# Means of the compressed caches: each half multiplied with the columns of the band that it touches

**Trace summary.** How to read it: one execution, slowest core, us unless ns; L and a number is a source line. 1 busy time by engine, 2 the same in 40 slices (tenths; PEclk the granted TensorE clock), 3 DMA queues, 4 the chain that set the end, 5 groups by cost and what they waited for, 6 DMA issues and landing times.

```text
span 1886.2 us, 32191 instructions
## 1 busy us (share of the span) xinstructions
PE 1784.0 (95%) x13639; PEld 1631.4 (86%) x13639; DVE 933.4 (49%) x1392; ACT 689.7 (37%) x1158; POOL 209.9 (11%) x198
## 2 busy tenths in 40 slices
PE   5998987899999999999999998899999999999996
PEld 4786555698977999999999998898969999999996
DVE  5894974447442644444312766646433644444223
ACT  2113754555234432222222428545244422222221
POOL 2451003221210000000000010113001000000000
PEclk9998999999999999999999999999999999999998
DMA  7897018745461122222222222536432222222221
GB/s 260 337 391 282 1 68 325 289 169 177 169 257 46 56 90 89 89 89 83 87 85 92 62 81 72 186 110 236 164 128 90 65 82 87 89 89 87 83 92 67
DMA packets 59656, 254.75 MB, mean 135 GB/s; under 512 B 10224, under 2 KB 10624, under 8 KB 45904
## 3 DMA queue, kind: packets, MB, share of 16 engines
q1 hardware_dynamic: 40320, 135.39, 21.9%
q0 software_dynamic: 14656, 109.53, 14.5%
q10 hardware_dynamic: 4576, 8.34, 1.2%
HBM read 244.89 MB, written 12.68 MB: 137 GB/s over the span
## 4 chain that ended last, share of the span: by engine, by line
PE 83%; DVE 9%; ACT 3%; DMA 3%; issue 1%; POOL 1%; SPq 0%; DVEq 0%; ACTq 0%; POOLq 0%
PE ps L1684 80%; PE ps L2018 2%; DMA mc<-in_cmpv,idx 1%; DVE small L1341 1%; DVE wring_r L1215 1%; ACT whi_r L723 1%; DVE work L1351 1%; DVE work L1170 1%; ACT work L923 1%; DMA big<-in_slck,idx 1%; DVE x L1175 1%; DVE mc L1645 1%; PE ps L1931 0%; DMA big<-in_mem 0%; DMA cst<-in_const 0%
## 5 line engine op out<-in xcount | busy, mean ns | idle before, releaser
L1684 PE MATMUL ps<-work_r,whi_r 128*128 128x272 f32 x4352 | 754.9, 290 | 17.7 <-DVE wring_r L1215 7.7
L1684 PEld LDWEIGHTS ps<-work_r,whi_r 128*128 128x128 f32 x4352 | 628.3, 189 | 28.8 <-issue 11.6
L723 ACT ACTIVATE whi_r<-wring 128x1024 fp32r<-128x1024 f32 (+1 forms) x232 | 242.4, 1045 | 783.6 <-PE ps L1684 782.4
L1684 PE MATMUL ps<-work_r,wring_r 128*128 128x272 f32 x2432 | 508.6, 290 | 0.0
L1215 DVE TENSOR_TENSOR wring_r<-wring,whi_r 128x1024 fp32r<-128x1024 f32 (+1 forms) x232 | 281.2, 1212 | 417.0 <-ACT whi_r L723 416.8
L1684 PEld LDWEIGHTS ps<-work_r,wring_r 128*128 128x128 f32 x2432 | 383.4, 190 | 0.0
L1684 PE MATMUL ps<-mc_r,whi_r 128*128 128x272 f32 x1216 | 246.4, 288 | 0.0
L598 POOL TENSOR_TENSOR sums<-sums 128x544 f32<-128x544 f32 (+1 forms) x60 | 83.9, 1399 | 1084.3 <-ACT sums L677 1082.8
L1684 PE MATMUL ps<-big_r,whi_r 128*128 128x272 f32 (+1 forms) x960 | 193.9, 287 | 0.0
L1684 PEld LDWEIGHTS ps<-mc_r,whi_r 128*128 128x128 f32 x1216 | 189.1, 188 | 0.2
L1684 PEld LDWEIGHTS ps<-big_r,whi_r 128*128 128x128 f32 x960 | 151.4, 189 | 0.6 <-DVE wring_r L1215 0.4
(11 more groups left out here) (314 smaller groups left out, 1983.6 us busy)
## 6 DMA issues: line engine op xcount, KB each, us to landing
wring<-w_ffn SPq DMA_DIRECT2D x88, 512.0 KB, 3.7
wring<-w_down SPq DMA_DIRECT2D x32, 512.0 KB, 3.6
mc<-in_memk POOLq DMA_DIRECT2D x12, 1024.0 KB, 9.3
wring<-w_w_out SPq DMA_DIRECT2D x16, 512.0 KB, 3.8
wring<-w_mk SPq DMA_DIRECT2D x16, 512.0 KB, 3.6
wring<-w_mv SPq DMA_DIRECT2D x16, 512.0 KB, 3.7
wring<-w_xq SPq DMA_DIRECT2D x16, 512.0 KB, 3.7
wring<-w_xo SPq DMA_DIRECT2D x16, 512.0 KB, 3.7
```

Source lines behind the costliest of these rows:

```text
L723: act.activation(dst, src, ACT.Copy).then_inc(S("w_hi"), 1)
L1684: return pe.matmul(out, lhsT, rhs, start=start, stop=stop, **kw)
```

**Starting point.**

| | us |
|---|---|
| measured time, median of 3 (1890.7 to 1891.56) | 1891.04 |
| span of the profiled execution | 1886.2 |
| TensorE matmul busy (share of span) | 1784.0 (95%) |
| VectorE busy | 933.4 (49%) |
| ScalarE busy | 689.7 (37%) |
| records of ps<-cst,big 128x256 (64, all in the first stage) | 17.5 |

**Computes.**

```python
CMP_BLOCK, CMP_STRIDE, CMP_RATIO = 32, 16, 2
def compress_kv(k, v, w_ck, w_cv):
    n_sub = -(-l // CMP_STRIDE)
    n_cmp = n_sub - CMP_RATIO + 1
    def block_means(x):
        xs = xs.reshape(b, n_sub, CMP_STRIDE, g, dh).sum(axis=2)
        acc = xs[:, :n_cmp]
        for r in range(1, CMP_RATIO):
            acc = acc + xs[:, r:r + n_cmp]
        return acc / CMP_BLOCK
    kc = jnp.einsum('bngd,gde->bnge', block_means(k), w_ck)
    vc = jnp.einsum('bngd,gde->bnge', block_means(v), w_cv)
```

**Patch.** The first half is multiplied with columns 0 to 127 of its band (128 columns), the second half with columns 126 to 255 (130 columns), in place of all 256 columns for each. The second matmul adds into the two columns that overlap.

```diff
                             pe.wait_ge(S("sub_ready"), n + 1)
-                            last = mm(ps[:, pa + kv, 0:NSUB], subs[:, n % 8, :], C("pair")[:, hh * NSUB:hh * NSUB + NSUB],
-                                      hh == 0, hh == 1)
+                            lo, hi = (0, P) if hh == 0 else (P - 2, NSUB)
+                            last = mm(ps[:, pa + kv, lo:hi], subs[:, n % 8, :], C("pair")[:, hh * NSUB + lo:hh * NSUB + hi],
+                                      hh == 0, hh == 1, skip_group_check=True)
```

**After the run.** Run time stayed within half a per cent, down by 0.34%.

The changed kernel took 1886.33 us (median of 8 runs, 1882.39 to 1889.63) against 1891.69 us of the kernel before in 8 runs beside it. The medians lie 5.4 us apart. The ratio of the two kernels is 0.9966, with a 95% interval of 0.9956 to 0.9976: 6.4 us faster (4.5 to 8.3). Timed again later, 11 runs against 21 of the kernel before, the ratio was 0.9985 (0.9976 to 0.9994): 2.8 us faster (1.1 to 4.5). Single runs of one kernel spread over up to 10 us (29 of the kernel before: 1886.3 to 1896.7), so an execution's span says little; what follows is read from the places that the change touches.

A forecast was written before the change was run, and what follows sets the result against it. From 79.68 us TensorE alone was taken to make up the chain of waits; before that, caches are waited for. The terms 0.2 + 3.4 + 1.8 = 5.4 us gave 1885.7 us, range 1883.5 to 1888.3 us.

The forecast's parts named there:

- The prediction's term for them: First stage, four groups of means that begin without idle time on TensorE's chain: 0.85 us each, 4 x 0.85 = 3.4 us.
- Tiles or weights that come late: Stretch of the four groups, DMA busy for 0.95: data now just in time may be waited for, costing 1 to 3 us.
- The first three groups: First stage up to 79.68 us, where caches are waited for: only about 0.2 us, one product, reaches the end.
- The eighth group: Group after a wait, at clock 0.50, taking 3.75 us, on the chain: halved, about 1.8 us won, at least 0.85.
- The prediction's condition: Eighth group: the 1.8 us holds if the clock stays down as long as before; 0.85 us at least.
- The low clock behind it: Around 169 us: some 10 us more of attention at half clock loses about 10 us, giving about 1895 us; slower: chance 0.03.

**Why the prediction was right about the time, and where its other terms were off.**

**The main cause.** The kernel is faster because four groups of means, those of caches 3 to 6, lie back to back with the projection on TensorE, which is the only engine on the chain there. Each group fell from 1.89 to 1.06 us, 3.3 us together. With these four alone narrowed the kernel was 3.6 us faster (1.7 to 5.3); with 1.73 us of extra products in each of them, 6.9 us in all, it was 6.6 us slower (4.2 to 9.1). The prediction's term for them was 4 x 0.85 = 3.4 us, and it was right. The size follows from the columns: at full clock a record of 256 columns starts 0.216 us after the one before it, one of 128 columns 0.11 us. The Trainium skill (FP8 and Floating Point Precision, TensorE Precision Notes) says that true FP32 takes four passes through the array. This case's trace agrees: each matmul shows as two records, and 0.216 us at 2.4 GHz is 518 cycles, about two passes of 256 columns in each record.

**Tiles or weights that come late: did not happen.** The prediction allowed 1 to 3 us for it, as DMA was busy for 0.95 of the stretch. After the change TensorE was busy for 74.13 of 74.13 us there, with DMA at 0.99.

**The first three groups: predicted 0.2 us won, in fact none or a loss.** The prediction saw rightly that they wait for VectorE's sums, so that a shorter group only makes a longer wait: with these three alone narrowed the time did not change (ratio 1.0000, 0.9991 to 1.0010), and in all eight traces (the kernel before, the whole change twice, five kernels with some groups narrow or longer) the projection chunk behind cache 2 starts 56.2 to 56.7 us after the first projection matmul. What it left out is that the wait can cost more than it takes up. With the three narrowed alone, the wait before the last pair of cache 2 was 2.46 us, against 1.67 in the kernel before, and the chunk behind it took 9.19 us instead of 7.50, part of it at a granted clock of 0.50. All three traces in which these groups were narrow (the whole change twice, this kernel) have one such low stretch of 3.4 us in this part, behind waits of 2.32 (after one of 0.71 in the same group), 2.88 and 2.46 us; the five traces in which they were wide have none, and their waits there were 1.2 to 1.8 us. Not every longer wait did it: one of 2.25 us in the same kernel, before the last pair of cache 1, was followed by full clock. The Trainium skill (TensorE: Matmul & The Clock Gate, What's actually happening) says that the clock is set by how busy the array has lately been; the traces agree in direction. That the longer wait is the cause is not shown by itself, as no run lengthened the wait alone.

The low stretch makes the chunk 1.7 us longer; what the kernel pays depends on where it lies. In the second trace of the whole change, and with the first three groups narrowed alone, it lies behind cache 2, and the 1.7 us stay: from that chunk to the prompt preparation it is 77.96 us where the first trace of the whole change has 76.27, and 81.29 with the three alone where the kernel before has 79.59. In the first trace it lies behind cache 1, took the place of the wait of 1.67 us before the last pair of cache 2, and cost nothing: the chunk behind cache 2 started 56.19 us after the first projection matmul, as in the kernel before. With caches 3 to 7 narrow and the first three left wide, the kernel was 4.5 us faster (2.8 to 6.4), beside 2.8 (1.1 to 4.5) for the whole change; the medians differ by 1.8 us, the size of that stretch, but the intervals overlap, so that the loss is shown in the traces and not in the time.

**The eighth group: predicted 1.8 us, in the first trace 0.6.** The group itself fell from 3.75 to 2.06 us at the low clock, as predicted. But the pooling product right behind it then lay in the low clock for longer, so the twelve records of both fell from 5.28 to 3.89 us, 1.39 us less. The prediction's condition, a clock that stays down as long as before, did not hold either: around the group it was at 0.50 for 10.2 us in the first trace of the changed kernel and for 6.8 us before, and from the prompt preparation's products to the transposes ahead of the attention only 0.6 us were left (21.56 to 20.94). In the second trace the low stretch was 6.8 us again, and 1.4 us were left (20.15). The shorter group did not lengthen it: the clock fell 4 us ahead of the group. With this group alone narrowed it was 10.2 us as well, though up to the group the kernel is the one before, and with the group wide it was 6.8 us in two traces and 10.2 in two. As a change of its own the eighth group can't be seen in the time: narrowed alone the ratio was 1.0004 (0.9994 to 1.0014), at most 1.1 us faster. Together with the four middle groups the time fell by 4.5 us against 3.6 for the four, which fits a share of it and proves none.

**The low clock behind it.** The fear was that shorter work would hold TensorE at half clock for some 10 us longer, and that this would cost about 10 us. The kernel before has 10.2 us at clock 0.50 in the attention behind the eighth group (180.7 to 190.9 us). With all eight groups narrow there were 0 us in one trace and 3.4 in the other, with five narrow 6.8. In the traces with only the four middle groups, only the eighth, only the first three or longer middle groups it stayed at 10.2. The price was mis-sized too: without these 10.2 us the first trace of the changed kernel won 2.2 us, not 10. The transposes ahead of the attention start at 178.19 us where they started at 181.37, 3.2 us earlier, and a group of twenty value products in the attention at 256.00 where it started at 261.41, 5.4 us earlier. Why it shrinks in some kernels, and whether it does so in most executions, stays open: there is one trace of each of the other kernels and two of the whole change. Nor did all of it reach the end in these two executions: their spans differ by 1.7 us only, and their mean granted clock is 0.984 in both.

**The sum.** Counted from the first projection matmul, the first trace of the changed kernel reaches the prompt preparation 3.3 us earlier than the kernel before, the transposes 3.9 and the value products 6.2 us earlier. These are the four groups' 3.3, 0.6 around the eighth group and 2.2 for the missing low clock. The second trace has 1.4, 2.8 and 4.9 us: 1.7 us and the 0.3 by which its chunk behind cache 2 starts later are lost ahead of the prompt preparation. Measured were 6.4 us (4.5 to 8.3) and, in the second timing, 2.8 us (1.1 to 4.5). The forecast of 5.4 us lies between them. That 3.4 us of it came true is the mechanism; that the other 2.0 us, for the first three groups and the eighth, came near a measured time is in part luck, as the terms of the clock that made it up have both signs and were not in the forecast.

**What to carry to other kernels.**

Shorten a matmul where TensorE runs without idle time and the gain is the records' own time, in both directions; where it waits for data, the gain goes into the wait, and a longer wait can be followed by a lower clock, which can cost more than was saved. So with a band matrix cut the columns where the chain is TensorE's own, and time the groups whose data come last by themselves. When the gain is a third of a per cent, read it from the distance between two landmarks in the trace, since single executions differ by more than that.

**What the runs showed of the hardware that was not expected.**

Among the projection chunks, waits of TensorE of 2.32, 2.46 and 2.88 us (the first with one of 0.71 us shortly before) were followed by 3.4 us at clock 0.50, one in each of three traces, and a chunk of 32 records then took 9.19 us in place of 7.50; after one of 2.25 us, and after all of 1.2 to 1.8 us, the clock stayed full. Around the eighth group the clock was at 0.50 for 6.8 us in four traces and for 10.2 in four, and in two kernels that are the same up to that group it was once the one and once the other. DMA at 0.99 of its time in the first stretch delayed no record of TensorE, whose 352 records there left no gap.
